# Moving the first weight transfers of a one-layer hybrid encoder to ScalarE's DMA queue

## The chip, the cores and the metric

The kernel runs as one program on the 8 cores of one Trainium2 chip. Every core works on its own 128 prompt tokens and its own 16 sample tokens; no data passes between cores. The time is the device time of the slowest core in microseconds (us), as the median of several runs. One execution of the program was profiled; the profile shows the slowest core of that execution, and times in it count from the first instruction.

The engines are called TensorE (PE, with its weight loads as PEld), VectorE (DVE), ScalarE (ACT), GpSimd (POOL) and SyncE (SP). A name with a q behind it (SPq, ACTq) is the instruction stream that issues DMAs. DMA queue q1 is the one SyncE issues to, q10 the one ScalarE issues to.

## What is computed

One layer of a streaming encoder, for a prompt and for eight running streams. Cut to what matters here:

```
h    = rmsnorm(x, norm_mix)
proj = h @ w_in                      # q, k, v of attention; q, f, i, g of a gated recurrence
o_sb = rmsnorm(stick_breaking(q_sb, k_sb, v_sb), sb_gain)
o_hg = rmsnorm(hgrn2(q_hg, k_hg, i_hg, f_hg), hg_gain) * silu(g_hg)
x    = x + concat(o_sb, o_hg) @ w_out
qm   = rmsnorm(x, norm_mem_q) @ w_mq
x    = x + softmax(qm @ mem_k.T * scale) @ mem_v @ w_mo
x    = x + square(relu(rmsnorm(x, norm_ffn) @ w_ffn1)) @ w_ffn2
y    = rmsnorm(x, norm_final)
```

All arrays are float32. The model width is 1024, there are 1024 prompt tokens, 8 attention heads of 64, 4 recurrence heads of 128, and 256 memory tokens.

## The kernel before

**Tiling.** The 1024 input features are eight blocks of 128 (kb = 0 to 7), one block on the 128 partitions at a time. Each core loads 1040 token columns (T) of x, one transfer of 520 KB for each kb, into `xs`. Weights come in units of 1024 columns (512 KB) from a table `UNITS`; the first six are K0, K1, V0, V1, V2, V3, then Q0, K2 and so on. They land in `raw_a`, which has three places (raw 0, 1 and 2); `raw_of` says which unit uses which place, and a load into a place waits until the unit that had it is used up (`load_unit`).

**Split products.** The products over all tokens are made of three matmuls each (`three`, lines 712 to 714): high half of the weights times high half of the tokens, high times low, low times high. So x and the wide weights are each split in two: ScalarE copies the high half (for x in `xsplit`, scaled by the norm's gain; for weights in `cut_hi_unit` or `k_lead`), and VectorE subtracts it from the original to get the low half (`xsplit`, `cut_lo_unit`, `k_lead`). The norm's divisor is applied to the result later, so matmuls begin before the sum of squares is known.

**The start.** TensorE first runs 20 warm-up products. Then, for each kb, `xsplit` makes the products of block kb of K0 and `second` those of block kb of K1, each for three column groups of tokens (352, 352 and 336): 18 matmuls for each kb in all, into six banks of PSUM. After the last kb come the first half of the first V tile, the ones-product that sums the squares (`xnorm`, line 835), and the rest of the V tiles. The squares are made by ScalarE (`xsq`) and added up by VectorE (line 1496); TensorE's line 835 waits for the last addition.

**The order.** The order of all engines' work is one list, made by `schedule()`: each engine walks through `STEPS` and does its part of each step, so a step that waits on an engine holds every later step of that engine. The weight columns of K0 and K1 come in parts: columns 0 to 127 of both units (one transfer of 128 KB, issued by ScalarE's queue at the start), columns 128 to 383 of both (256 KB, issued by SyncE's queue between x block 0 and x block 1), and columns 384 to 1023 of each unit (two transfers of 320 KB, issued by SyncE's queue behind x block 2). SyncE's queue also issues all of x, a table of constants and the later units.

**Cross-attention.** Much later, after the four products of w_mq (`own_product`, MQ units 0 to 3), TensorE makes the scores against the memory keys. Function `scores(b)` made heads 2b and 2b+1 (line 1086); `scores(0)` stands ahead of the last MQ product, then come four products for the sample tokens (line 1123), which wait for VectorE's query of head 3 (line 1680), and then `scores(1)`. VectorE takes the maximum of each group (line 1685) in the order 0, 2 (sample), 1.

Of the kernel before, what the change touches and what calls it, by code (L numbers as in the profile page):

```python
# [24 lines left out]
P = 128  # L25
# [119 lines left out]
def schedule():  # L145
# [9 lines left out]
    steps += [("warm",), ("k_lead", 0), ("xsplit", 0), ("second", 0), ("k_lead", 1), ("xsplit", 1), ("second", 1)]  # L155
    for kb in range(2, KB):
# [6 lines left out]
        steps += [("second", kb), ("xsq", kb - 2)]  # L163
# [118 lines left out]
def build(nc, a, o):  # L282
    ctx = ExitStack()
    with ctx:
# [26 lines left out]
        w_hi = [sb(f"w_hi{i}", [UW], F32R) for i in range(SLOTS)]  # L311
        w_lo = [sb(f"w_lo{i}", [UW], F32R) for i in range(SLOTS)]
# [233 lines left out]

        def load_lead(eng, n):

            c = K_LEADS[n]
            eng.dma_start(raw_a[:, 0:2, c], a["w"][0:2, :, c].rearrange("u p c -> p u c")).then_inc(S[f"kf_in{n}"], 16)  # L550
# [158 lines left out]
        def _(pe):  # L709
# [93 lines left out]
            def xsplit(kb):  # L803

                if kb < len(K_LEADS):
                    pe.wait_ge(S["kf_lo"], 2 * kb + 1)
                elif kb == K_FIRST // P:
                    wait_cut(pe, UNIT["K", 0])
# [8 lines left out]
            def second(kb):  # L817

                if kb < len(K_LEADS):
                    pe.wait_ge(S["kf_lo"], 2 * kb + 2)  # L820
                elif kb == K_FIRST // P:
                    wait_cut(pe, UNIT["K", 1])
# [260 lines left out]
            def scores(b):  # L1083
                for h in (2 * b, 2 * b + 1):
                    pe.wait_ge(S["mq_out"], h + 1)
                    last = pe.matmul(PS[:, 2 + b, h % 2 * NMEM:(h % 2 + 1) * NMEM], cq[:, h, 0:OWN], mkT[:, h, :],
                                     start=True, stop=True)
                last.then_inc(S["cr_z"], 1)

            for h in range(HEADS):  # L1090
# [3 lines left out]
                else:  # L1094
                    if h == 3:
                        pe.wait_ge(*evacuated(("MV", 1, 1)))
                        pe.wait_ge(*normed(("MK", HEADS - 1, 0)))
                        scores(0)
# [21 lines left out]
            pe.wait_ge(S["cr_pad"], 1)  # L1120
            pe.wait_ge(S["mq_out"], HEADS)
# [4 lines left out]
            scores(1)  # L1126
# [54 lines left out]
        def _(act):  # L1181
            load_lead(act, 0)
            act.preload_act_table_set("natural_log_exp_and_others")
# [4 lines left out]
            def xsplit(kb):  # L1188
                act.wait_ge(S["landed_gains"], 16)
                act.wait_ge(x_in[kb], 16)  # L1190
                for t0, t1 in x_parts(kb):
                    act_(H[:, kb, 0, t0:t1], xs[:, kb, t0:t1], ACT.Copy, "x_hi", scale=gain(G_MIX, kb))

            def k_lead(n):
                act.wait_ge(S[f"kf_in{n}"], 16)
                for i in range(2):
                    act_(w_hi[i][:, K_LEADS[n]], raw[i][:, K_LEADS[n]], ACT.Copy, "kf_hi")

# [275 lines left out]
        def _(dve):  # L1474
# [9 lines left out]
            def k_lead(n):  # L1484
                c = K_LEADS[n]
                for i in range(2):
                    dve.wait_ge(S["kf_hi"], 2 * n + i + 1)
                    dve.tensor_tensor(w_lo[i][:, c], raw[i][:, c], w_hi[i][:, c].bitcast(F32),
                                      ALU.subtract).then_inc(S["kf_lo"], 1)
# [314 lines left out]
```

## Time and profile before

| what | value |
|---|---|
| median of 3 runs | 475.11 us (474.61 to 475.34) |
| the profiled execution, its own time | 474.45 us |
| its span, first to last instruction | 472.6 us (cores: 471.3 to 472.6) |
| granted TensorE clock, mean | 0.996 to 0.999 of 2.4 GHz on all cores |
| TensorE busy | 459.3 us (97%) |
| VectorE, ScalarE, GpSimd busy | 188.2, 182.5 and 67.9 us |
| DMA | 73.21 MB, 155 GB/s over the span |

The busy share of TensorE leaves some 13 us of the span in which it did nothing. The timeline view lists instructions in order of time, merged where equal ones follow each other, with the idle time of the engine ahead of a row and what ended it. The wait view adds up those idle times by what ended them. The DMA view gives queues and issues in a stretch.

### The profile page before, as it was taken

To read this page: it belongs to the slowest core of one execution; us is meant where nothing else is said; L and a number is where in the kernel's file an instruction comes from. 1 tells how busy PE (TensorE), PEld (TensorE's weight loads), DVE (VectorE), ACT (ScalarE), POOL (GpSimd) and SP (SyncE) were. 2 spreads that over 40 slices of the span, in tenths; PEclk is the share of its full clock that TensorE was granted. 3 is DMA by queue.
4 is the path that set the end of the run, shared out by engine and by line. 5 is a ranking of instruction groups with operands and counts; after the bars stand their busy time and mean duration, and the time that the engine had idled before them with its cause. 6 is when DMAs were issued, how large, how long until landed. Compare 5 with 4: busy or idle time off the path is not lost.

```text
span 472.6 us, 8101 instructions; the slowest of 8 cores (471.3 to 472.6 us)
## 1 busy us (share of the span) xinstructions
PE 459.3 (97%) x3443; PEld 421.8 (89%) x3443; DVE 188.2 (40%) x303; ACT 182.5 (39%) x341; POOL 67.9 (14%) x98
## 2 busy tenths in 40 slices
PE   7899999999999999999999989999999999999994
PEld 7887888698988999978887989997999999999994
DVE  2787000085857975384575554115211111000001
ACT  3974211375686857444342446224411111001011
POOL 0002100021112221400121222210311111000000
PEclk9999999999999999999999999999999999999998
DMA  7956231012212112171011348999999899998101
GB/s 165 307 182 161 84 136 44 23 48 90 69 46 90 47 43 91 46 222 46 4 43 46 100 168 254 331 310 311 328 305 336 294 260 259 277 277 256 45 1 50
DMA packets 21796, 73.21 MB, mean 155 GB/s; under 512 B 2544, under 2 KB 4144, under 8 KB 21760
## 3 DMA queue, kind: packets, MB, share of 16 engines
q1 hardware_dynamic: 18832, 65.48, 44.2%
q0 software_dynamic: 1984, 6.72, 5.1%
q8 instruction: 27, 0.44, 0.4%
q10 hardware_dynamic: 944, 0.50, 0.4%
q14 instruction: 9, 0.07, 0.1%
HBM read 69.90 MB, written 2.75 MB: 154 GB/s over the span
## 4 chain that ended last, share of the span: by engine, by line
PE 87%; DMA 4%; DVE 4%; ACT 2%; issue 1%; SPq 0%; DVEq 0%; ACTq 0%
PE PS L725 38%; PE PS L762 7%; PE PS L763 6%; PE PS L764 6%; PE PS L712 6%; PE PS L713 6%; PE PS L714 6%; DMA sbuf_raw_a<-w 2%; DMA sbuf_xs<-xT 2%; PE PS L902 2%; PE PS L869 2%; PE PS L757 2%; PE PS L887 2%; PE PS L979 1%; ACT sbuf_lf L1186 1%
## 5 line engine op out<-in xcount | busy, mean ns | idle before, releaser
L712 PE MATMUL PS<-sbuf_H,sbuf_w_hi 128*128 128x352 f32 (+1 forms) x192 | 63.6, 331 | 4.0 <-DVE sbuf_H L1480 4.0
L713 PE MATMUL PS<-sbuf_H,sbuf_w_hi 128*128 128x352 f32 (+1 forms) x192 | 61.8, 322 | 0.0
L714 PE MATMUL PS<-sbuf_H,sbuf_w_lo 128*128 128x352 f32 (+1 forms) x192 | 61.7, 321 | 0.0
L725 PE MATMUL PS<-sbuf_hc,sbuf_raw 128*128 128x144 f32 x476 | 59.4, 286 | 0.1
L725 PEld LDWEIGHTS PS<-sbuf_hc,sbuf_raw 128*128 128x128 f32 x476 | 58.8, 190 | 0.3 <-ACT sbuf_hc L1186 0.3
L725 PE MATMUL PS<-sbuf_u,sbuf_raw 128*128 128x144 f32 x416 | 51.3, 286 | 0.0
L725 PEld LDWEIGHTS PS<-sbuf_u,sbuf_raw 128*128 128x128 f32 x416 | 51.1, 190 | 0.0
L712 PEld LDWEIGHTS PS<-sbuf_H,sbuf_w_hi 128*128 128x128 f32 x192 | 36.1, 188 | 8.5 <-issue 5.9
L714 PEld LDWEIGHTS PS<-sbuf_H,sbuf_w_lo 128*128 128x128 f32 x192 | 36.2, 189 | 0.0
L713 PEld LDWEIGHTS PS<-sbuf_H,sbuf_w_hi 128*128 128x128 f32 x192 | 36.2, 188 | 0.0
L1186 ACT ACTIVATE sbuf_sqc<-sbuf_h_own 128x144 f32<-128x144 f32 x24 | 7.7, 323 | 73.3 <-DVE sbuf_h_own L1717 58.5
L468 DVE TENSOR_TENSOR sbuf_w_lo<-sbuf_raw_a,sbuf_w_hi 128x1024 fp32r<-128x1024 f32 (+1 forms) x19 | 22.8, 1203 | 27.3 <-ACT sbuf_w_hi L461 27.3
L1186 ACT ACTIVATE sbuf_V<-PS,sbuf_r_tok 128x512 f32<-128x512 f32 x16 | 10.9, 686 | 56.5 <-PE PS L764 55.3
L762 PE MATMUL PS<-sbuf_w_hi,sbuf_H 128*128 128x512 f32 x80 | 32.5, 406 | 0.0
L764 PE MATMUL PS<-sbuf_w_hi,sbuf_H 128*128 128x512 f32 x80 | 31.5, 393 | 0.0
L763 PE MATMUL PS<-sbuf_w_lo,sbuf_H 128*128 128x512 f32 x80 | 31.4, 393 | 0.0
L1714 DVE TENSOR_TENSOR sbuf_t<-sbuf_t,sbuf_Rc 128x288 f32<-128x288 f32 x16 | 7.3, 458 | 56.8 <-ACT sbuf_t L1186 56.8
L1186 ACT ACTIVATE sbuf_t<-PS 128x288 f32<-128x288 f32 x16 | 6.6, 412 | 54.1 <-PE PS L725 54.1
L1186 ACT ACTIVATE sbuf_E<-sbuf_E 128x1024 f32<-128x1024 f32 (+1 forms) x27 | 26.7, 987 | 1.8 <-DVE sbuf_E L1533 1.2
L1717 DVE TENSOR_TENSOR sbuf_h_own<-PS,sbuf_h_own 128x144 f32<-128x144 f32 x8 | 2.5, 308 | 59.9 <-PE PS L725 59.9
L725 PE MATMUL PS<-sbuf_h_own,sbuf_raw_a 128*128 128x144 f32 x192 | 25.5, 286 | 0.0
L725 PEld LDWEIGHTS PS<-sbuf_h_own,sbuf_raw_a 128*128 128x128 f32 x192 | 24.8, 190 | 0.6
(276 smaller groups left out, 850.5 us busy)
## 6 DMA issues: line engine op xcount, KB each, us to landing
sbuf_raw<-w SPq DMA_DIRECT2D x65, 512.0 KB, 8.1
sbuf_raw_a<-w SPq DMA_DIRECT2D x49, 512.0 KB, 5.4
sbuf_xs<-xT SPq DMA_DIRECT2D x8, 520.0 KB, 12.0
sbuf_xm<-memT POOLq DMA_DIRECT2D x1, 1024.0 KB, 9.9
sbuf_raw_a<-w SPq DMA_DIRECT2D x2, 320.0 KB, 10.9
sbuf_h_own<-xT POOLq DMA_DIRECT2D x1, 576.0 KB, 6.4
sbuf_sk<-sk POOLq DMA_DIRECT2D x1, 512.0 KB, 6.8
sbuf_sv<-sv POOLq DMA_DIRECT2D x1, 512.0 KB, 7.8
```

The source lines that it names most:

```text
L468: dve.tensor_tensor(w_lo[SLOT[u]][:, c], raw[raw_of(u)][:, c], w_hi[SLOT[u]][:, c].bitcast(F32), ALU.subtract).then_inc(S["cut_lo"], 1)
L712: pe.matmul(out, w[0], x[0], start=first, stop=False)
L713: pe.matmul(out, w[0], x[1], start=False, stop=False)
L714: return pe.matmul(out, w[1], x[0], start=False, stop=last)
L725: last = pe.matmul(out, raw[raw_of(u)][:, b * P:(b + 1) * P], x[:, first + n, :], start=first + n == 0, stop=first + n == (of or len(block ...
L757: last = pe.matmul(PS[0:x16.shape[-1], bank, :], x16, w[:, cols], start=kb == n == 0, stop=kb == KB - 1 and n == 1)
L762: pe.matmul(out, hi, w_h[:, cols], start=kb == 0, stop=False)
L763: pe.matmul(out, hi, w_l[:, cols], start=False, stop=False)
L764: last = pe.matmul(out, lo, w_h[:, cols], start=False, stop=kb == KB - 1)
L869: even = pe.matmul(z_of(j)[:, keys], Q[0:HD, p, 0:OWN], KeyT[0:HD, p, keys], start=True, stop=True)
L887: last = pe.transpose(PS[:, bank, b * P:(b + 1) * P], E[j % 2][:, (4 * n + b) * P:(4 * n + b + 1) * P], ident)
L1186: act.activation(out, in_, f, **kw).then_inc(S[done], 1)
```

## The change

- ScalarE's queue now issues all columns of K0 and K1, always both units in one transfer (`load_both`): columns 0 to 127 (128 KB) and 128 to 383 (256 KB) at the beginning, columns 384 to 639 (256 KB) behind its three copies of x block 0, columns 640 to 1023 (384 KB) behind its three copies of x block 1. SyncE's queue keeps x, the constants and the units from V0 on.
- The copies and subtractions of these columns are made for both units at once, so `w_hi` and `w_lo` become one tensor each. The step "cut K0" now stands for columns 384 to 639 of both units and comes behind x block 2 as before; "cut K1" stands for columns 640 to 1023 of both and comes behind x block 4. TensorE waits for them ahead of kb 3 and kb 5.
- V0 is cut behind x block 7 instead of x block 6, and some squares move with it.
- `raw_of` changes: V0 goes to raw 2 and its load waits for nothing; V1 goes to raw 0, V2 to raw 1 and V3 to raw 2. The loads of V1 and V2 wait until both K cuts are done.
- In the cross-attention, the score of head 2 goes ahead of the sample products.

The diff, cut to its core:

```diff
-    return (0, 1, 0, RAWS_CUT, 1)[CUT[u]] if CUT[u] < 5 else (CUT[u] + 1) % RAWS_CUT
+    return (0, 1, RAWS_CUT, 0, 1, RAWS_CUT)[CUT[u]] if CUT[u] < 6 else (CUT[u] + 1) % RAWS_CUT
...
-        if kb == 2:
-            cut("K", 0)
-            cut("K", 1)
-        if kb == KB - 2:
+        if kb in (2, 4):
+            cut("K", kb // 2 - 1)
+        if kb == KB - 1:
             cut("V", 0)
...
+K_RESTS = (slice(3 * P, 5 * P), slice(5 * P, UW))
...
-                sp.wait_ge(S["cut_lo"], CUT[before] + 1)
+                sp.wait_ge(S["cut_lo"], max(CUT[before] + 1, len(K_RESTS)))
...
-                if kb == 1:
-                    load_lead(sp, 1)
                 sp.dma_start(xs[:, kb, :], a["xT"][kb]).then_inc(x_in[kb], 16)
-                if kb == 2:
-                    load_unit(sp, FIRST_TWO[0])
-                    load_unit(sp, FIRST_TWO[1])
...
+            def score(h):
...
             pe.wait_ge(S["cr_pad"], 1)
+            score(2)
             pe.wait_ge(S["mq_out"], HEADS)
...
-            scores(1)
+            score(3).then_inc(S["cr_z"], 1)
...
             load_lead(act, 0)
+            load_lead(act, 1)
...
+                if kb < len(K_RESTS):
+                    load_both(act, K_RESTS[kb], landed[kb])
```

The first place is ScalarE from the last copy of x block 0 to the copies of the K columns. In the rows below, `sbuf_H` written from `sbuf_xs` is the high half of x, and `x_in1` and the like say that an x block has landed. Before:

```order
L1186 ACTIVATE sbuf_H<-sbuf_xs,sbuf_gains 128x336
L1186 ACTIVATE sbuf_w_hi0<-sbuf_raw_a 128x256 [waits kf_in1]
L1186 ACTIVATE sbuf_w_hi1<-sbuf_raw_a 128x256
L1186 ACTIVATE sbuf_H<-sbuf_xs,sbuf_gains 128x352 [waits x_in1,landed_gains]
L1186 ACTIVATE sbuf_H<-sbuf_xs,sbuf_gains 128x352
L1186 ACTIVATE sbuf_H<-sbuf_xs,sbuf_gains 128x336
L1186 ACTIVATE sbuf_H<-sbuf_xs,sbuf_gains 128x1040 [waits x_in2,landed_gains]
L461 ACTIVATE sbuf_w_hi0<-sbuf_raw_a 128x640 [waits landed0]
L461 ACTIVATE sbuf_w_hi1<-sbuf_raw_a 128x640 [waits landed1]
```

The same place of ScalarE after the change:

```order
L1187 ACTIVATE sbuf_H<-sbuf_xs,sbuf_gains 128x336
L557 DMA sbuf_raw_a<-w 128x2x256
L1187 ACTIVATE sbuf_w_hi<-sbuf_raw_a 128x2x256 [waits kf_in1]
L1187 ACTIVATE sbuf_H<-sbuf_xs,sbuf_gains 128x352 [waits x_in1,landed_gains]
L1187 ACTIVATE sbuf_H<-sbuf_xs,sbuf_gains 128x352
L1187 ACTIVATE sbuf_H<-sbuf_xs,sbuf_gains 128x336
L557 DMA sbuf_raw_a<-w 128x2x384
L1187 ACTIVATE sbuf_H<-sbuf_xs,sbuf_gains 128x1040 [waits x_in2,landed_gains]
L468 ACTIVATE sbuf_w_hi<-sbuf_raw_a 128x2x256 [waits landed0]
```

Two DMA issues now stand in ScalarE's row of copies, the second right ahead of the copy of x block 2, and only 256 columns of each K unit are copied behind it.

The second place is ScalarE around x blocks 6 and 7 and the cut of V0, the copy of 128x1024 into `sbuf_w_hi`. Before:

```order
L1186 ACTIVATE sbuf_H<-sbuf_xs,sbuf_gains 128x1040 [waits x_in6,landed_gains]
L461 ACTIVATE sbuf_w_hi2<-sbuf_raw_a 128x1024 [waits landed0]
L1186 ACTIVATE sbuf_sq<-sbuf_xs 128x1040 [waits x_acc]
L1186 ACTIVATE sbuf_H<-sbuf_xs,sbuf_gains 128x1040 [waits x_in7,landed_gains]
L1186 ACTIVATE sbuf_sq<-sbuf_xs 128x1040 [waits x_acc]
L461 ACTIVATE sbuf_hi3<-sbuf_raw_a 128x1024 [waits landed2]
```

The same place after the change:

```order
L1187 ACTIVATE sbuf_H<-sbuf_xs,sbuf_gains 128x1040 [waits x_in6,landed_gains]
L1187 ACTIVATE sbuf_H<-sbuf_xs,sbuf_gains 128x1040 [waits x_in7,landed_gains]
L468 ACTIVATE sbuf_w_hi<-sbuf_raw_a 128x1024 [waits landed2]
L1187 ACTIVATE sbuf_sq<-sbuf_xs 128x1040 [waits x_acc] x2
L468 ACTIVATE sbuf_hi3<-sbuf_raw_a 128x1024 [waits landed0]
```

The copy of x block 7 has moved ahead of V0's cut and of a square; VectorE's order moves in the same way.

The third place is TensorE behind the last MQ product. Before (`mq_out` counts the queries that VectorE has finished):

```order
L725 MATMUL PS<-sbuf_hc,sbuf_raw14 128x144 x7
L1123 MATMUL PS<-sbuf_cmk,sbuf_cq 32x256 [waits mq_out,cr_pad,cr_in]
L1123 MATMUL PS<-sbuf_cmk,sbuf_cq 32x256 x3
L1086 MATMUL PS<-sbuf_mkT,sbuf_cq 128x256 [waits mq_out] x2
L1133 MATMUL PS<-sbuf_cst,sbuf_cp 128x128 [waits cr_p]
```

The same place after the change:

```order
L729 MATMUL PS<-sbuf_hc,sbuf_raw14 128x144 x7
L1085 MATMUL PS<-sbuf_mkT,sbuf_cq 128x256 [waits mq_out,cr_pad,cr_in]
L1123 MATMUL PS<-sbuf_cmk,sbuf_cq 32x256 [waits mq_out]
L1123 MATMUL PS<-sbuf_cmk,sbuf_cq 32x256 x3
L1085 MATMUL PS<-sbuf_mkT,sbuf_cq 128x256 [waits mq_out]
L1133 MATMUL PS<-sbuf_cst,sbuf_cp 128x128 [waits cr_p]
```

One of the two scores behind the sample products now stands ahead of them.

## Rows read from the trace of the kernel before

**Rows 1.** The page, chain that ended last: share of the span by engine.

```profile
PE 87%; DMA 4%; DVE 4%; ACT 2%; issue 1%; SPq 0%; DVEq 0%; ACTq 0%
```

**Rows 2.** Waits of TensorE, whole span: us in total, times, longest us.

```profile
PE PS L712 <- DVE sbuf_H L1480: 4.0, 4, 1.2
...
PE PS L712 <- DVE sbuf_w_lo L468: 1.2, 1, 1.2
...
PE PS L1123 <- DVE sbuf_cq L1680: 0.5, 1, 0.5
```

**Rows 3.** Timeline of TensorE, start to 39 us: start, us, instruction, idle before.

```profile
13.00 0.40 PE L712 MATMUL PS<-sbuf_H,sbuf_w_hi 128*128 128x352 f32 x1 [0.72 <-DVE sbuf_H L1480]
...
19.98 0.40 PE L712 MATMUL PS<-sbuf_H,sbuf_w_hi 128*128 128x352 f32 x1 [1.03 <-DVE sbuf_H L1480]
...
31.31 0.32 PE L714 MATMUL PS<-sbuf_H,sbuf_w_lo 128*128 128x336 f32 x1
32.65 0.43 PE L712 MATMUL PS<-sbuf_H,sbuf_w_hi 128*128 128x352 f32 x1 [1.02 <-DVE sbuf_H L1480]
...
35.61 0.39 PE L762 MATMUL PS<-sbuf_w_hi,sbuf_H 128*128 128x512 f32 x1
...
38.39 1.91 PE L835 MATMUL PS<-sbuf_sq,sbuf_cst 128*128 128x352 f32 x6
```

**Rows 4.** Timeline of ScalarE in the same stretch.

```profile
11.65 2.75 ACT L1186 ACTIVATE sbuf_H<-sbuf_xs,sbuf_gains 128x352 fp32r<-128x352 f32 x4 [1.32 <-DMA sbuf_xs<-xT]
...
17.34 1.16 ACT L1186 ACTIVATE sbuf_H<-sbuf_xs,sbuf_gains 128x1040 fp32r<-128x1040 f32 x1 [0.39 <-DMA sbuf_xs<-xT]
...
27.84 1.06 ACT L461 ACTIVATE sbuf_w_hi<-sbuf_raw_a 128x1024 fp32r<-128x1024 f32 x1 [2.82 <-DMA sbuf_raw_a<-w]
...
29.77 1.15 ACT L1186 ACTIVATE sbuf_H<-sbuf_xs,sbuf_gains 128x1040 fp32r<-128x1040 f32 x1
```

**Rows 5.** Timeline of VectorE in the same stretch.

```profile
14.44 1.30 DVE L1480 SCALAR_TENSOR_TENSOR sbuf_H<-sbuf_xs,sbuf_gains,sbuf_H 128x1040 fp32r<-128x1040 f32 x1 [0.61 <-ACT sbuf_H L1186]
...
18.54 1.30 DVE L1480 SCALAR_TENSOR_TENSOR sbuf_H<-sbuf_xs,sbuf_gains,sbuf_H 128x1040 fp32r<-128x1040 f32 x1 [1.33 <-ACT sbuf_H L1186]
...
31.30 1.30 DVE L1480 SCALAR_TENSOR_TENSOR sbuf_H<-sbuf_xs,sbuf_gains,sbuf_H 128x1040 fp32r<-128x1040 f32 x1
...
34.80 2.58 DVE L1496 TENSOR_TENSOR sbuf_sq<-sbuf_sq 128x1040 f32<-128x1040 f32 x2
```

**Rows 6.** Timeline of the issuing streams: an issue on ScalarE's, two on SyncE's.

```profile
0.74 0.49 ACTq L550 DMA_DIRECT2D sbuf_raw_a<-w  x1
...
3.09 2.42 SPq L567 DMA_DIRECT2D sbuf_raw_a<-w  x2
```

**Rows 7.** DMA view: queues at 3.0 to 3.5 us; packets at 7 to 9.

```profile
q1 hardware_dynamic: 32, 0.05, 150.6%
q10 hardware_dynamic: 95, 0.04, 30.0%
...
DMA packets 249, 0.39 MB, mean 194 GB/s; under 512 B 18, under 2 KB 201, under 8 KB 249
```

**Rows 8.** The page, part 6: issues over the whole span, median us to landing.

```profile
sbuf_raw_a<-w SPq DMA_DIRECT2D x49, 512.0 KB, 5.4
```

**Rows 9.** A stretch: us, busy of the engines, granted clock, DMA share, GB/s.

```profile
9.00:25.00 16.00, 14.04 (x86) 13.57 (x87) 12.59 (x17) 13.45 (x17) 0.00 (x0) 1.00 0.97 306
```

**Rows 10.** Timeline of TensorE and VectorE at the scores, 323 to 327 us.

```profile
323.67 0.64 PE L1123 MATMUL PS<-sbuf_cmk,sbuf_cq 128*32 128x256 f32 x8 [0.49 <-DVE sbuf_cq L1680]
324.24 1.13 PE L1086 MATMUL PS<-sbuf_mkT,sbuf_cq 128*128 128x256 f32 x4
...
325.21 0.60 PE L1133 MATMUL PS<-sbuf_cst,sbuf_cp 128*128 128x128 f32 x4
...
325.41 0.69 DVE L1685 TENSOR_REDUCE sbuf_small<-PS 128x2 f32<-128x512 f32 x1 [0.43 <-PE PS L1086]
...
326.88 0.44 PE L1133 MATMUL PS<-sbuf_cst,sbuf_cp 128*128 128x128 f32 x2 [0.18 <-DVE sbuf_cp L1694]
```

More of the change, by code:

```diff
@@ L153, in group @@
         steps.append(("group", x))
-    steps += [("warm",), ("k_lead", 0), ("xsplit", 0), ("second", 0), ("k_lead", 1), ("xsplit", 1), ("second", 1)]
-    for kb in range(2, KB):
+    steps.append(("warm",))
+    for kb in range(KB):
+        if kb < len(K_LEADS):
+            steps.append(("k_lead", kb))
         steps.append(("xsplit", kb))
-        if kb == 2:
-            cut("K", 0)
-            cut("K", 1)
-        if kb == KB - 2:
+        if kb in (2, 4):
+            cut("K", kb // 2 - 1)
+        if kb == KB - 1:
             cut("V", 0)
-        steps += [("second", kb), ("xsq", kb - 2)]
+            steps.append(("xsq", KB - 4))
+        steps.append(("second", kb))
+        if kb >= 2 and kb != KB - 2:
+            steps.append(("xsq", kb - 2))
     cut("V", 1)
@@ L310, in build @@
         xo = h_own
-        w_hi = [sb(f"w_hi{i}", [UW], F32R) for i in range(SLOTS)]
-        w_lo = [sb(f"w_lo{i}", [UW], F32R) for i in range(SLOTS)]
+        w_hi_a, w_lo_a = (sb(x, [SLOTS, UW], F32R) for x in ("w_hi", "w_lo"))
+        w_hi = [w_hi_a[:, i, :] for i in range(SLOTS)]
+        w_lo = [w_lo_a[:, i, :] for i in range(SLOTS)]
         raw_a = sb("raw_a", [RAWS_A, UW])
@@ L544, in build, with load_both @@
         EL = small[:, 16:24]
+        def load_both(eng, c, done):
+            eng.dma_start(raw_a[:, 0:2, c], a["w"][0:2, :, c].rearrange("u p c -> p u c")).then_inc(done, 16)
         def load_lead(eng, n):
-            c = K_LEADS[n]
-            eng.dma_start(raw_a[:, 0:2, c], a["w"][0:2, :, c].rearrange("u p c -> p u c")).then_inc(S[f"kf_in{n}"], 16)
+            load_both(eng, K_LEADS[n], S[f"kf_in{n}"])
         def store_rows(eng, n):
@@ L805, in xsplit @@
                 if kb < len(K_LEADS):
-                    pe.wait_ge(S["kf_lo"], 2 * kb + 1)
-                elif kb == K_FIRST // P:
-                    wait_cut(pe, UNIT["K", 0])
+                    pe.wait_ge(S["kf_lo"], kb + 1)
+                elif kb in (3, 5):
+                    wait_cut(pe, FIRST_TWO[kb // 2 - 1])
                 for g, (t0, t1) in enumerate(FEATS):
@@ L1082, in _ @@
                 mixed(c, True).then_inc(S["wo_done"], 1)
[L1083 to L1088, printed above, removed]
+            def score(h):
+                pe.wait_ge(S["mq_out"], h + 1)
+                return pe.matmul(PS[:, 2 + h // 2, h % 2 * NMEM:(h % 2 + 1) * NMEM], cq[:, h, 0:OWN], mkT[:, h, :],
+                                 start=True, stop=True)
             for h in range(HEADS):
@@ L1097, in _ @@
                         pe.wait_ge(*normed(("MK", HEADS - 1, 0)))
-                        scores(0)
+                        score(0)
+                        score(1).then_inc(S["cr_z"], 1)
                     last = own_product(out, UNIT["MQ", h], range(KB), hc)
@@ L1192, in xsplit @@
                     act_(H[:, kb, 0, t0:t1], xs[:, kb, t0:t1], ACT.Copy, "x_hi", scale=gain(G_MIX, kb))
+                if kb < len(K_RESTS):
+                    load_both(act, K_RESTS[kb], landed[kb])
             def k_lead(n):
                 act.wait_ge(S[f"kf_in{n}"], 16)
-                for i in range(2):
-                    act_(w_hi[i][:, K_LEADS[n]], raw[i][:, K_LEADS[n]], ACT.Copy, "kf_hi")
+                x, hi, _ = both_units(K_LEADS[n])
+                act_(hi, x, ACT.Copy, "kf_hi")
             def xsq(kb):
@@ L1484, in k_lead @@
             def k_lead(n):
[L1485 to L1489, printed above, removed]
+                x, hi, lo = both_units(K_LEADS[n])
+                dve.wait_ge(S["kf_hi"], n + 1)
+                dve.tensor_tensor(lo, x, hi.bitcast(F32), ALU.subtract).then_inc(S["kf_lo"], 1)
             def xsq(kb):
```

29 lines of the change are left out of this document (13 added, 16 removed).

## The prediction, made before the changed kernel ran

> **What bounds the kernel now.** I read the chain that ended last first: TensorE holds 87% of it [rows 1], so only time that TensorE spends waiting can be won. The wait view says where that is. Over the whole span TensorE waits 4.0 us for the low halves of x, in four pieces, then once 1.2 us for a weight cut and once 0.5 us for a query [rows 2]. The 1.2 us piece is far from the change. The four pieces are all in the start, and behind them TensorE runs without a wait of note until the late stages, so a microsecond won in the start should reach the end: whatever the other engines do in between, they do it on TensorE's results.
>
> In the timeline the starts are seen one by one [rows 3]. The products of kb 1 start at 13.00, those of kb 3 at 19.98, those of kb 7 at 32.65, and the first V product at 35.61. One kb takes 2.87 us: the last matmul of kb 6 starts at 31.31, 71 matmuls after 19.98, so 0.160 us each, times 18. Each of the three waits has its own cause in the rows of ScalarE and VectorE:
> - kb 1 waits for x block 1, which lands at 11.65 [rows 4]; its copy, its low half and the hand-over end at 13.00.
> - kb 3 waits for x block 3, which lands at 17.34, behind 640 KB of K columns in the same queue [rows 4]; the low half runs from 18.54 to 19.84 [rows 5].
> - kb 7 waits for a copy that starts only at 29.77, because ScalarE stood from 25.0 to 27.84 waiting for V0, whose cut came ahead of it in its order [rows 4]. The low half then starts at 31.30 [rows 5].
>
> **The change, part by part.**
>
> *The V0 cut behind x block 7.* Block 7 is queued ahead of V0 in SyncE's queue, so it is there by 27.84 at the latest. Even then its copy (1.15) and low half (1.30) are done by 30.3. The third wait goes, and it is not replaced, as long as kb 7 starts after 30.4.
>
> *Lead columns on ScalarE's queue.* x block 0 no longer runs alone ahead of the 256 KB. That may make it later, but TensorE stood idle for 0.72 us ahead of kb 1 [rows 3], so up to there it costs nothing. x block 1 has the same bytes ahead of it or beside it as before (constants of the gains, both leads, block 0), so I leave it at 11.65 and kb 1 at 13.00.
>
> *Two issues among ScalarE's copies.* An issue on ScalarE's stream took 0.49 us; on SyncE's, with a backlog, two took 2.42, so 1.2 each [rows 6]. The first stands where ScalarE waits for x block 1 anyway (1.32 us idle there [rows 4]) and is hidden; with a block 1 that lands sooner it would cost its 0.5. The second stands right ahead of the copy of x block 2, behind which are its low half and TensorE. Before, that low half ran from 14.44 to 15.74 [rows 5], and TensorE wanted it at 13.00 + 2.87 = 15.87: there is no slack. x block 2 also shares the DMA engines with the 256 KB issued before it, at most 256 KB at 306 GB/s [rows 9], 0.86 us. The two delays overlap, since ScalarE issues while the block lands. So kb 2 comes later by 0.4 to 1.2 us; I take 0.5, the single issue on the same stream, and kb 2 starts at 16.4.
>
> *x block 3.* Ahead of it now stand 256 KB of K columns instead of 640; the last 384 KB are issued about 13.2, and mostly come behind it. That is 384 KB at 306 GB/s, 1.25 us sooner. Against it stands the size of the pieces. At 7 to 9 us, when the 256 KB lead was moving in pieces of 1 KB (201 of 249 packets under 2 KB), 0.39 MB went at 194 GB/s [rows 7]: the 0.19 MB of large pieces would take 0.6 us at 306 GB/s, which leaves 1.4 us for 0.2 MB, twice what it takes in large ones. The new 256 KB are such pieces, so 0.7 us goes back. Block 3 lands 0.5 us sooner, kb 3 could start at 19.4, and TensorE is free at 16.4 + 2.87 = 19.3. From 19.4 on, five kb without a wait: 19.4 + 5 × 2.87 = 33.75, against 35.61. That is 1.85 us.
>
> *From both sides.* If block 3 comes no sooner, kb 3 starts at 19.98 and V at 34.3: 1.3 us. An issue that holds ScalarE for 1.2 us gives the same (kb 2 at 17.1, V at 17.1 + 6 × 2.87 = 34.3). If nothing delays kb 2, V starts at 13.00 + 7 × 2.87 = 33.1: 2.5 us.
>
> *What is late next.* TensorE reaches the ones-product (38.39) 2.78 us behind the first V product [rows 3], and it waits for the last addition of squares, which ended at 37.38 [rows 5]. In VectorE's new order one 1.2 us low half goes ahead of V0's cut, while V0 itself, still the last of the same bytes, lands at about 27.8 again. The additions end at about 36.2, and the ones-product comes at 36.3 at the earliest: a gain of 2.1 us is the ceiling unless V0 is sooner. I take 1.8 for the start, near the middle of 1.3 and 2.1, and near the 1.85 that the steps give.
>
> *The units behind.* The load of V1 now waits for the second K cut, which follows block 4's low half, by my steps at 22 to 23. It has to be there for its copy behind V0's and two squares, at about 31 (27.84 + 3 × 1.06 [rows 4]); a load of a unit takes 5.4 us in the median [rows 8]. Q0's load moves behind V3's cut; TensorE uses it only after three V tiles. Both cost nothing. Copies for two units at once save ScalarE and VectorE under 0.1 us a time, beside waits; I count nothing.
>
> *The score.* TensorE idles 0.49 us ahead of the sample products, and two scores behind them take from 324.24 to 325.21, 0.48 each [rows 10]. One fits into the idle time. What comes next has to move too: TensorE's wait at 326.88 is for VectorE, and VectorE's chain to it waited 0.43 us for this very pair of scores [rows 10]. So 0.4 is won; if VectorE's chain didn't move, nothing.
>
> **The sum.** 1.8 + 0.4 = 2.2 us. The profiled execution took 474.45, so 472.25 for one like it; the median stands 0.66 above it, and 475.11 − 2.2 = 472.9.
>
> **A rule against it.** Packets of ScalarE's queue and of SyncE's moved in the same half microsecond, 95 beside 32 [rows 7]: one does not wait for the other. The Trainium skill, in "DMA: Bandwidth & Descriptors", section "Issuing engines are not separate DMA queues", says that transfers of all issuing engines run on the same 16 DMA engines and interleave, and that a second issuer saves only the time of issuing. By that rule nothing lands sooner, and what is left is the new place of V0's cut and the score; the first rival prices that.
>
> **The rivals.**
> - *Block 3 no sooner.* The K columns, in their small pieces, take as much from x as they did in its queue. For it: the packets above; against it: 384 KB have no need to move before block 3. The start gives 1.3, the sum 1.7: 473.4.
> - *All sooner.* Between 7 and 9 us the DMA engines moved 194 GB/s, later 306 [rows 7, 9]; a second queue may fill that. x blocks 1 to 3 and V0 land up to 0.8 sooner, and kb 1 to 7 run without a wait: 2.5 + 0.4, 472.2.
> - *Given back at the squares.* The small pieces (256 KB of 1 KB, 384 KB of 1.5 KB, perhaps 1.2 us more in all) delay everything behind, V0 among it. With V0 at 29.4 the additions end at 37.8 and TensorE gains only 0.5 in the start; with the score, 474.3.
> - *Slower: the last K columns starve.* They share with a backlog of five x blocks and V0, and ScalarE's order puts their copy ahead of the copy of x block 5. From their landing it takes about 4.6 us (copy 0.9 and square 1.0, estimated from the 1.06 for 1024 columns, copy 1.15, low half 1.3, hand-over [rows 4, 5]) until kb 5 may start. kb 5 must start by 27.4 for the gain not to be gone (35.61 + 0.4 − 3 × 2.87), so this decides from a landing at 22.8. Served in turn, packet for packet, they would land near 21; at 24.9, half-way from there to V0, the kernel is 2.1 us slower: 477.2. Against it: 95 packets beside 32 is no starving.
>
> **How the numbers follow.** The forecast has a chance of 0.50, block 3 no sooner 0.24, all sooner 0.08, given back 0.11, slower 0.07. About 0.2%, 0.95 us, is what a measurement of this kernel can tell from no change, so the first three are faster (0.82), the fourth counts as same (0.11), the last as slower (0.07). The range takes in the first two cases with their spread and reaches to the third and fourth: 472.0 to 474.3.
>
> **What would show it.** In the changed profile TensorE should have no wait ahead of kb 7, a wait of about 0.5 us ahead of kb 2, kb 3 starting between 19.3 and 20.0, the first V product between 33.3 and 34.3, and the ones-product 36.3 to 37.0 with at most a short wait for the additions. At the scores the wait for the query should shrink to under 0.1 us. I am wrong if ScalarE waits long for a K transfer in the middle of x, if kb 5 waits, or if V0 lands well after 28.

## The result, and the profile after

Every ratio below is of a kernel to the kernel before, run beside it on the same chip; executions in which a die of the chip ran at a lower clock throughout are left out of all numbers.

| kernel | median, us | ratio to before |
|---|---|---|
| before (6 runs) | 474.96 (474.55 to 475.34) | 1 |
| changed (6 runs) | 477.98 (477.14 to 478.73) | 1.006 [1.005, 1.0071] |

The change makes the kernel 3.0 us slower. The prediction had 472.9 with a range of 472.0 to 474.3, so it missed by 5 us and has the wrong sign. The profiled execution of the changed kernel took 477.14 us, with a span of 475.3 us on core 7, the slowest, against 472.6 before.

The wait view of TensorE, changed kernel (us in total, times, longest us):

```profile
PE PS L716 <- DVE sbuf_H L1483: 5.0, 2, 3.6
...
PE PS L716 <- DVE sbuf_w_lo L477: 1.2, 1, 1.2
...
PE PS L1133 <- DVE sbuf_cp L1695: 0.2, 1, 0.2
```

Four waits of at most 1.2 us each [rows 2] have become two, but one of them lasts 3.6. The wait of 0.5 for the query is gone. Timeline of TensorE in the start (start, us, instruction, idle before):

```profile
10.27 0.40 PE L716 MATMUL PS<-sbuf_H,sbuf_w_hi 128*128 128x352 f32 x1 [1.38 <-DVE sbuf_H L1483]
...
22.98 0.40 PE L716 MATMUL PS<-sbuf_H,sbuf_w_hi 128*128 128x352 f32 x1 [3.61 <-DVE sbuf_H L1483]
...
38.85 0.39 PE L766 MATMUL PS<-sbuf_w_hi,sbuf_H 128*128 128x512 f32 x1
...
41.62 1.91 PE L835 MATMUL PS<-sbuf_sq,sbuf_cst 128*128 128x352 f32 x6
```

The row at 22.98 is kb 3, which started at 19.98 before [rows 3]. TensorE was free for it at 19.37. Neither kb 1 nor kb 7 waits any more on this core. From kb 3 to the first V product it is 15.87 us, though five kb without a wait take 5 × 2.87 = 14.35: kb 3 to 7 were themselves slower.

Why kb 3 is late stands in ScalarE's timeline:

```profile
8.99 0.37 ACTq L557 DMA_DIRECT2D sbuf_raw_a<-w  x1
...
11.76 0.37 ACTq L557 DMA_DIRECT2D sbuf_raw_a<-w  x1
...
18.85 0.63 ACT L468 ACTIVATE sbuf_w_hi<-sbuf_raw_a 128x512 fp32r<-128x512 f32 x1 [3.99 <-DMA sbuf_raw_a<-w]
19.39 1.05 ACT L1187 ACTIVATE sbuf_sq<-sbuf_xs 128x1040 f32<-128x1040 f32 x1
20.35 1.15 ACT L1187 ACTIVATE sbuf_H<-sbuf_xs,sbuf_gains 128x1040 fp32r<-128x1040 f32 x1
...
24.95 0.84 ACT L468 ACTIVATE sbuf_w_hi<-sbuf_raw_a 128x768 fp32r<-128x768 f32 x1 [1.43 <-DMA sbuf_raw_a<-w]
...
30.78 1.04 ACT L468 ACTIVATE sbuf_w_hi<-sbuf_raw_a 128x1024 fp32r<-128x1024 f32 x1
```

I call the two transfers issued behind x blocks 0 and 1 the first rest (256 KB, columns for kb 3 and 4) and the last rest (384 KB, for kb 5 to 7). The leads are the two transfers at the beginning (columns 0 to 383). The first rest is issued at 8.99 and is there for ScalarE only at 18.85, 9.9 us later. The last one takes 13.2 us, from 11.76 to 24.95. Before, in SyncE's queue, the columns of both units for all of kb 3 to 7 were there by 15.25; the second of the two cuts:

```profile
15.25 0.74 ACT L461 ACTIVATE sbuf_w_hi<-sbuf_raw_a 128x640 fp32r<-128x640 f32 x1 [0.22 <-DMA sbuf_raw_a<-w]
```

The list of steps holds the copy of x block 3 behind the first rest's cut and a square, so that copy starts at 20.35 instead of 17.34 [rows 4], the 3.0 us that kb 3 is late. It doesn't wait for x block 3 itself. The DMA view of the stretch 2.6 to 2.8 us shows its issue under way, with the time from issue to landing:

```profile
sbuf_xs<-xT SPq DMA_DIRECT2D x1, 520.0 KB, 13.2
```

So the block had landed by about 15.8, some 1.5 us sooner than before. With its copy ahead of the cut, kb 3 would have waited for the first rest alone, whose low half VectorE made from 19.59 to 20.28. By that estimate kb 3 would have started at about 20.4: the late rest accounts for some 0.4 of the 3.0 us directly, and the fixed order behind it for the other 2.6. No run tried that order. V0's cut at 30.78 waits for nothing, where it stood 2.82 us before [rows 4].

What did the first rest do in those 9.9 us? The DMA view of the stretch 10 to 11 us shows one queue alone (packets, MB, share of 16 engines):

```profile
q1 hardware_dynamic: 82, 0.29, 90.8%
```

And the stretch 15 to 16 us shows both:

```profile
q1 hardware_dynamic: 70, 0.26, 76.7%
q10 hardware_dynamic: 70, 0.07, 20.1%
```

From 9 to 10 us ScalarE's queue moved the last 14 packets of the second lead, then nothing from 10 to 12 us, one packet from 12 to 13 and 15 from 13 to 14: about 4 us pass between the issue and the first packets. From 15 us on the two queues take turns, 70 packets to 70, 74 to 76, 88 to 86. But a packet of x is 4 KB and one of the first rest 1 KB, so beside x ScalarE's queue gets a fifth of the bytes (0.07 of 0.33 MB from 15 to 16 us) and at most a third (0.10 of 0.31 from 17 to 18). The Trainium skill, "DMA: Bandwidth & Descriptors", section "Queues, rings and completion order", says that each DMA engine goes round the queues that have work, a packet at a time. The 70 to 70 agree with that. The same page's "Specifications" give about 0.6 us to the first byte of such a queue; with x blocks waiting in the other queue it was some 4 us here, and the measurement decides.

The rest of the loss is TensorE's clock. The stretches of core 7 (us, busy of PE, PEld, DVE, ACT and POOL, granted clock, DMA share, GB/s):

```profile
20.00:23.00 3.00, 0.02 (x1) 0.06 (x1) 1.75 (x3) 3.00 (x4) 0.00 (x0) 1.00 0.98 220
23.00:26.00 3.00, 3.00 (x14) 3.00 (x15) 2.30 (x3) 1.57 (x3) 0.00 (x0) 0.73 0.92 322
26.00:30.00 4.00, 4.00 (x22) 4.00 (x22) 4.00 (x4) 4.00 (x5) 0.00 (x0) 0.78 0.37 91
```

The same stretches before, on core 1, the slowest:

```profile
23.00:26.00 3.00, 3.00 (x21) 3.00 (x20) 3.00 (x4) 2.02 (x3) 0.00 (x0) 1.00 1.03 339
26.00:30.00 4.00, 4.00 (x27) 4.00 (x26) 1.93 (x2) 2.16 (x3) 0.00 (x0) 1.00 0.51 202
```

Behind the 3.6 us of idling the granted clock is a mixture of the two levels (1.2 and 2.4 GHz), 0.73 and 0.78 in the mean; before, it was 1.00. Six of the eight cores idled 3.4 to 4.0 us ahead of kb 3, and all six fell below 0.8 in one of the stretches. Cores 2 and 3 idled 2.24 and 2.49 us and kept 1.00 there; core 3 has the shortest span of the eight, 472.7.

So the account of core 7 against the profile before (its slowest core, 1) is: kb 3 later, +3.0; kb 3 to 7 at the lower clock, 15.87 − 14.35 = +1.5; the wait of kb 7 gone, −1.3 (kb 3 to V took 35.61 − 19.98 = 15.63 before, 1.28 above 14.35); the wait of the query gone, −0.5. Together +2.7, which is the difference of the spans.

### The profile page after: what moved, and what is told of

The parts are those of the page before. It is cut to its first block, busy times and chain, and to the rows that moved or that the text cites. A ratio compares the mean times of both kernels' runs of the same rounds, so it can differ in the third digit from the quotient of the medians.

```text
span 475.3 us, 8097 instructions; the slowest of 8 cores (472.7 to 475.3 us)
## 1 busy us (share of the span) xinstructions
PE 461.5 (97%) x3443; PEld 424.1 (89%) x3443; DVE 188.1 (40%) x301; ACT 181.9 (38%) x339; POOL 68.1 (14%) x98
## 4 chain that ended last, share of the span: by engine, by line
PE 89%; DMA 4%; DVE 4%; ACT 2%; issue 1%; DVEq 0%; SPq 0%; ACTq 0%
PE PS L729 37%; PE PS L716 7%; PE PS L717 7%; PE PS L718 7%; PE PS L766 6%; PE PS L767 6%; PE PS L768 6%; DMA sbuf_raw_a<-w 2%; DMA sbuf_xs<-xT 2%; PE PS L902 2%; PE PS L869 2%; PE PS L761 2%; PE PS L887 2%; PE PS L979 1%; ACT sbuf_lf L1187 1%
## 5 line engine op out<-in xcount | busy, mean ns | idle before, releaser
L716 PEld LDWEIGHTS PS<-sbuf_H,sbuf_w_hi 128*128 128x128 f32 x192 | 36.7, 191 | 9.3 <-issue 7.7
L717 PEld LDWEIGHTS PS<-sbuf_H,sbuf_w_hi 128*128 128x128 f32 x192 | 36.8, 191 | 0.0
L477 DVE TENSOR_TENSOR sbuf_w_lo<-sbuf_raw_a,sbuf_w_hi 128x1024 fp32r<-128x1024 f32 (+2 forms) x19 | 22.9, 1203 | 29.1 <-ACT sbuf_w_hi L468 29.1
```

The source lines that it names most:

```text
L477: dve.tensor_tensor(lo, x, hi.bitcast(F32), ALU.subtract).then_inc(S["cut_lo"], 1)
L716: pe.matmul(out, w[0], x[0], start=first, stop=False)
L717: pe.matmul(out, w[0], x[1], start=False, stop=False)
```

## Experiments

The median stands beside that of the kernel before on the same chip.

### Which part of the change

**The two gains alone.** First the kernel before with only the new order of the scores:

```diff
+            score(2)
             pe.wait_ge(S["mq_out"], HEADS)
...
-            scores(1)
+            score(3).then_inc(S["cr_z"], 1)
```

> The kernel before with the score of head 2 ahead of the sample products, and nothing else. Theory: the 0.49 us wait ahead of the sample products is filled with a score of 0.48, VectorE's chain moves with it, and 0.4 us is won: 474.5 to 474.7. Rival: VectorE's chain does not move and the next wait (0.18 us before) grows by as much: 475.0, no change.

Measured 474.33 beside 474.83, ratio 0.9987 [0.9977, 0.9997]. The wait for the query is gone from the wait view. Then the kernel before with V0's cut behind x block 7 and nothing else:

```diff
-        if kb == KB - 2:
+        if kb == KB - 1:
             cut("V", 0)
+            steps.append(("xsq", KB - 4))
```

> The kernel before with V0's cut behind x block 7 instead of block 6, and nothing else. Theory: kb 7's wait of 1.0 us (1.2 with the hand-over) is gone and the ones-product that sums the squares takes nothing back, since the additions come 1.2 us sooner too: 473.7 to 474.0. Rival: the additions or the V cuts come late and take it back: 474.8 to 475.0.

Measured 473.82 beside 474.83, ratio 0.9983 [0.9974, 0.9993]. Its wait view has one wait less of the four in the start, and still the query's:

```profile
PE PS L715 <- DVE sbuf_H L1483: 3.5, 3, 1.6
...
PE PS L1126 <- DVE sbuf_cq L1683: 0.5, 1, 0.5
```

Both gains are real, so the rest of the change loses not 3 us but over 4.

**The queue of the rests.** The changed kernel, with both rests issued by SyncE behind x block 2:

```diff
                 sp.dma_start(xs[:, kb, :], a["xT"][kb]).then_inc(x_in[kb], 16)
+                if kb == 2:
+                    load_both(sp, K_RESTS[0], landed[0])
+                    load_both(sp, K_RESTS[1], landed[1])
...
-                if kb < len(K_RESTS):
-                    load_both(act, K_RESTS[kb], landed[kb])
```

> The changed kernel, but the last two K transfers (256 and 384 KB) are issued by SyncE's queue again, behind x block 2; everything else stays changed. Theory Q, the K pieces starve in ScalarE's queue beside the x blocks (they landed at 18.85 and 24.95 in the profile of the changed kernel): they land before 16 here, kb 3 starts at 19.5 to 20.0, kb 7 waits for nothing, the first V product starts near 34.3, and the time is 1.3 to 1.9 us below the kernel before, 473.1 to 473.7. Rival S, the new order of cuts and loads is at fault, whoever issues the transfers: it stays above the kernel before, 477 to 478.

Measured 474.08 beside 474.83, ratio 0.9985 [0.9969, 1.0]. Sizes, places of the cuts and order of the list are those of the changed kernel; only the queue and the moment of issue differ, and 0.75% is back. So the new order of cuts and loads isn't the loss; how the rests are issued is. The gain over before was expected to be a little larger, and its interval reaches 1.

**The clock.** The changed kernel, with ten products whose result is not used, ahead of kb 3, in the time in which TensorE waits:

```diff
+                    if kb == 3:
+                        for _ in range(10):
+                            pe.matmul(PS[:, 0, 0:P], S0[:, 0, :], S0[:, 1, :], start=True, stop=True)
```

> The changed kernel with 10 products of zeros ahead of kb 3, into a bank of PSUM that is not in use, so that TensorE is busy for about 3.3 us of its wait there. Theory C, the wait itself costs 3 us but it also costs TensorE its clock behind it (0.73 to 0.78 of full from 23 to 30 us on the slowest core of the profile, 0.5 to 0.6 on others): the clock stays at full and 1.2 to 1.8 us come back, 476.2 to 476.8. Rival W, the wait alone is the loss: 477.9 or a little more, since the products may end late.

Measured 476.86 beside 474.83, ratio 1.004 [1.0024, 1.0056]. In its profile kb 3 is as late as in the changed kernel (22.1 us in the mean of the cores, 22.0 there), and the clock stays. On core 7:

```profile
22.72 0.40 PE L716 MATMUL PS<-sbuf_H,sbuf_w_hi 128*128 128x352 f32 x1 [0.87 <-DVE sbuf_H L1486]
...
37.04 0.39 PE L766 MATMUL PS<-sbuf_w_hi,sbuf_H 128*128 128x512 f32 x1
```

```profile
23.00:26.00 3.00, 3.00 (x21) 3.00 (x20) 3.00 (x4) 3.00 (x5) 0.00 (x0) 1.00 0.95 304
```

From kb 3 to V it is 14.32 us, five kb at full clock, against 15.87. About a third of the net loss (0.2 of 0.6%; the intervals are 0.1 to 0.2% wide on either side) is the clock that fell behind the wait; the rest is the wait.

### Why the rests are late in ScalarE's queue

**The queue without the rest of the change.** The kernel before, with its two 320 KB transfers, in pieces of 2.5 KB, issued by ScalarE behind x blocks 0 and 1:

```diff
-                if kb == 2:
-                    load_unit(sp, FIRST_TWO[0])
-                    load_unit(sp, FIRST_TWO[1])
...
+                if kb < 2:
+                    load_unit(act, FIRST_TWO[kb])
```

> The kernel before, where only the two transfers of 320 KB (640 columns of one K unit each, pieces of 2.5 KB) are issued by ScalarE's queue, behind its copies of x blocks 0 and 1. Theory Q2: the queue alone makes the loss, and piece size changes only the share; packets are taken in turn, the first lands at 15.5 to 16.5, the second at 18 to 20, ScalarE holds the copy of x block 3 for both, kb 3 starts at 22 to 24 and TensorE's clock falls behind the wait: 477.5 to 480. Rival P: pieces of 1 KB are the trouble, and with 2.5 KB the transfers get 38% of the bytes and land by 15.5: 475 to 476.

Measured 480.78 beside 474.75, ratio 1.0124 [1.0102, 1.0145], the largest loss of all. kb 3 needs both transfers here. ScalarE's and TensorE's timelines of core 7:

```profile
17.84 0.74 ACT L461 ACTIVATE sbuf_w_hi<-sbuf_raw_a 128x640 fp32r<-128x640 f32 x1 [3.43 <-DMA sbuf_raw_a<-w]
20.20 0.74 ACT L461 ACTIVATE sbuf_w_hi<-sbuf_raw_a 128x640 fp32r<-128x640 f32 x1 [1.62 <-DMA sbuf_raw_a<-w]
...
24.43 0.63 PE L709 MATMUL PS<-sbuf_H,sbuf_w_hi 128*128 128x352 f32 x1 [5.38 <-DVE sbuf_H L1479]
```

The first is issued at 8.98, and in the stretch 9 to 12 us ScalarE's queue moves nothing, with 3 packets from 12 to 13, as in the changed kernel. The queue was idle here at the issue, where in the changed kernel it still moved a lead. So the late beginning comes neither from pieces of 1 KB nor from a transfer ahead in the same queue. All eight cores wait 4.3 to 5.6 us, and on each the granted clock is 0.50 to 0.54 in one of the stretches 23 to 26 and 26 to 30 us.

**A shorter backlog.** The changed kernel, with SyncE issuing an x block only when the third block ahead of it has landed:

```diff
+                if kb >= 3:
+                    sp.wait_ge(x_in[kb - 3], 16)
                 sp.dma_start(xs[:, kb, :], a["xT"][kb]).then_inc(x_in[kb], 16)
```

> The changed kernel, where SyncE issues x block n only when block n - 3 has landed, so that at most three are under way when ScalarE's queue gets its transfers. Theory B: the 4 to 5 us from the issue of the first rest to its first packets are the backlog of SyncE's queue that the DMA engines have taken on already; with three blocks under way they begin 2 to 3 us behind the issue, and the first rest lands at 14 to 16.5; kb 3 starts near 20.5 and the time is 474.5 to 476. Rival T: only the taking in turn counts, and the first packets come as late as before: 477 to 478, no change.

Measured 475.81 beside 474.75, ratio 1.0028 [1.0013, 1.0043]. The first rest is cut at 15.5 to 16.4 instead of 17.2 to 18.9, and kb 3 starts at 19.6 to 20.6. Its beginning is hardly sooner: issued at 9.05 on core 7, it has 3 packets from 12 to 13 us. What changed is its share afterwards; the stretch 14 to 15 us:

```profile
q10 hardware_dynamic: 139, 0.13, 52.5%
q1 hardware_dynamic: 38, 0.12, 50.4%
```

With SyncE's queue often empty, ScalarE's gets most of the turns. So the expected time came, but not for the expected reason: the transfer didn't begin 2 to 3 us behind its issue. The time isn't back because the last rest is still late. On core 7 it is issued at 11.87 and its cut starts at 23.13; kb 5 waits for what stands behind that cut:

```profile
23.13 0.85 ACT L468 ACTIVATE sbuf_w_hi<-sbuf_raw_a 128x768 fp32r<-128x768 f32 x1 [1.25 <-DMA sbuf_raw_a<-w]
...
27.95 0.40 PE L718 MATMUL PS<-sbuf_H,sbuf_w_hi 128*128 128x352 f32 x1 [1.55 <-DVE sbuf_H L1485]
```

On the other cores that wait for kb 5 (0.2 to 1.0 us), kb 5 comes 4.4 to 4.5 us behind that cut.

**All four at the beginning.** The changed kernel, with both rests issued by ScalarE right behind the leads:

```diff
             load_lead(act, 1)
+            load_both(act, K_RESTS[0], landed[0])
+            load_both(act, K_RESTS[1], landed[1])
```

> The changed kernel, with all four K transfers issued by ScalarE's queue at the beginning, none behind x. Theory Q2: what hurts is packets taken in turn, one from ScalarE's queue for one of 4 KB from SyncE's (70 beside 70 from 15 to 16 us in the profile of the changed kernel), plus 4 us from issue to first packet. Both leads and the first rest are then served beside x blocks 0 to 4; the first rest lands at 13 to 16 instead of 17.2 to 18.9, x is later for it, and the time comes out between the kernel before and the changed one: 475 to 477. Rival L: only the late issue (at 8 to 9 us, behind x block 0) hurts: the first rest lands before 13, kb 3 starts at 20 or before, and the time is 473.5 to 474.5.

Measured 473.97 beside 474.75, ratio 0.9984 [0.9968, 1.0001]. I had expected that the packets of 1 and 1.5 KB would hold up x for 475 to 477. They do hold up x, but only so that kb 2 waits 0.3 to 1.9 us on seven cores and kb 3 then hardly at all. Only on two cores does a cut wait for a rest (0.21 on core 2; 0.73 and 1.29 on core 3). So ScalarE's queue as such isn't the loss; the issue in the middle of x is.

**One place earlier.** The first rest as a third issue at the beginning, the last behind the copies of x block 0:

```diff
             load_lead(act, 1)
+            load_both(act, K_RESTS[0], landed[0])
...
-                if kb < len(K_RESTS):
-                    load_both(act, K_RESTS[kb], landed[kb])
+                if kb == 0:
+                    load_both(act, K_RESTS[1], landed[1])
```

> The changed kernel with both rests issued by ScalarE one place earlier: the first as a third issue at the beginning, the last behind the copies of x block 0. Theory (a transfer is slow if it is issued late, behind another queue's backlog, and fine if it is issued before that): the first rest lands by 15 to 16, TensorE doesn't wait 2 us for it, the ratio is 0.997 to 1.000 (473.3 to 474.8). The last rest, issued at about 9, lands at 18 to 21, in time. Rival (ScalarE's queue is slow whenever it is used beside SyncE's): the first rest lands past 17 as in the changed kernel, kb 3 starts at 22 or later, and the ratio is 1.003 to 1.006.

Measured 473.60 beside 474.62, ratio 0.9976 [0.9963, 0.9988]. ScalarE's timeline of core 7, on which the last rest is issued at 7.22:

```profile
14.58 0.62 ACT L468 ACTIVATE sbuf_w_hi<-sbuf_raw_a 128x512 fp32r<-128x512 f32 x1
...
19.12 0.83 ACT L468 ACTIVATE sbuf_w_hi<-sbuf_raw_a 128x768 fp32r<-128x768 f32 x1
```

Neither cut waits for its transfer. ScalarE's queue still has the first rest to move when the last is issued, and its packets don't stop: 68 to 73 in the stretch 12 to 13 us, 76 to 68 a us later. About there their mean size goes from 1 KB to over 1.3 KB (0.07 MB in 68 packets, then 0.10 in 76), so the last rest begins some 5 to 6 us behind its issue, and a late start of 4 us can't be seen. It has landed by 19.12, in time for kb 5, which can't start before 16.06 + 3 × 2.87 = 24.7 on this core (kb 2 starts at 16.06).

**Only the last rest on ScalarE's queue.** This is the transfer that the prediction's slower rival named. The first rest goes to SyncE, behind x block 2:

```diff
+                if kb == 2:
+                    load_both(sp, K_RESTS[0], landed[0])
...
-                if kb < len(K_RESTS):
-                    load_both(act, K_RESTS[kb], landed[kb])
+                if kb == 1:
+                    load_both(act, K_RESTS[1], landed[1])
```

> The changed kernel, with the first rest (256 KB, for kb 3 and 4) issued by SyncE behind x block 2, and only the last rest (384 KB, for kb 5 to 7) by ScalarE behind its copies of x block 1. The prediction's slower rival was about this transfer. If the loss is the first rest alone (theory): the last rest lands at 19 to 22, in time for kb 5, and the ratio is 0.997 to 1.000 (473.5 to 474.8). If the last rest starves beside the backlog as that rival says: it lands behind 22.8, kb 5 waits 1 us or more, and the ratio is 1.001 to 1.005 (475.3 to 477.2).

Measured 477.33 beside 474.62, ratio 1.0048 [1.003, 1.0066]: my theory that the first rest alone makes the loss fell. It is issued at 11.45 on core 2, where it is worst; in the stretch 16 to 17 us it moves 68 packets beside 99, and from 22 to 23 none. Two packets of it come only from 23 to 24:

```profile
q1 hardware_dynamic: 74, 0.27, 99.0%
q10 hardware_dynamic: 2, 0.00, 1.2%
```

Its cut, and kb 5:

```profile
24.31 0.85 ACT L468 ACTIVATE sbuf_w_hi<-sbuf_raw_a 128x768 fp32r<-128x768 f32 x1 [4.72 <-DMA sbuf_raw_a<-w]
...
28.75 0.63 PE L718 MATMUL PS<-sbuf_H,sbuf_w_hi 128*128 128x352 f32 x1 [3.75 <-DVE sbuf_H L1485]
```

On the eight cores the cut starts at 22.3 to 24.3 and kb 5 4.4 us later. The last rest by itself thus undoes the two gains and adds over 2 us (2.7 by the medians, 2.3 by the ratio, from three executions). In the changed kernel it delays kb 5 on one core only (core 2, 1.49 us): a kb 3 that is 2 to 3 us late gives it time.

### What is left to win

**The last rest behind x block 4, in SyncE's queue.** Here only 256 KB stand ahead of x block 3:

```diff
+                if kb in (2, 4):
+                    load_both(sp, K_RESTS[kb // 2 - 1], landed[kb // 2 - 1])
...
-                if kb < len(K_RESTS):
-                    load_both(act, K_RESTS[kb], landed[kb])
```

> The run with the last two K transfers in SyncE's queue, but the last one (384 KB) behind x block 4 instead of block 2. Theory: in one queue bytes land in the order of issue, so x block 3 lands 384 KB sooner, 1.2 us (at about 16.5 instead of 17.8 in the mean of the cores), kb 3 waits less than 0.4 us on every core, and the clock does not fall anywhere: 0.8 to 1.3 us below the run with both behind block 2, 472.9 to 473.4. Rival: the last K columns come late for kb 5 or the ones-product waits for the additions: no gain over that run, 474.2.

Measured 475.66 beside 474.75, ratio 1.0008 [0.9994, 1.0023], no gain. kb 3 no longer waits on seven cores, but kb 5 does on six, 0.9 to 1.5 us, for x block 5. ScalarE's and TensorE's rows of core 7, then a stretch:

```profile
23.58 1.17 ACT L1189 ACTIVATE sbuf_H<-sbuf_xs,sbuf_gains 128x1040 fp32r<-128x1040 f32 x1 [1.45 <-DMA sbuf_xs<-xT]
...
26.23 0.40 PE L718 MATMUL PS<-sbuf_H,sbuf_w_hi 128*128 128x352 f32 x1 [1.28 <-DVE sbuf_H L1483]
```

```profile
18.00:23.00 5.00, 5.00 (x33) 5.00 (x33) 4.92 (x5) 3.33 (x4) 0.00 (x0) 1.00 0.98 283
```

kb 5 starts no sooner than before (19.98 + 2 × 2.87 = 25.72). I read that as a limit of the bytes: with the DMA engines 98% busy, the same bytes have to come before kb 5 in whichever order, and a wait that is taken from kb 3 comes back there. Three of its eight cores had a granted clock of 0.69, 0.69 and 0.81 at 12.5 to 18 us, behind 1.92, 3.19 and 2.38 us of idling ahead of an early kb. The profiled execution, 474.07, is the fastest of eleven, and what made the others up to 2.6 us longer isn't known.

**The two gains together, and the leads.** First the kernel before with the scores and V0's cut (both diffs above):

> The kernel before with V0's cut moved and with the new order of the scores, nothing else: K columns and issues as before. Alone these two gave 0.9983 and 0.9987. If they lie on separate stretches of TensorE's path they add: ratio 0.997, 473.4 to 473.8. If the second is swallowed by what the first makes late: 0.998. No wait ahead of kb 7 and none of 0.5 us at the late query; kb 3 at about 20 as before. It would beat both kernels.

Then also the second lead issued by ScalarE at the beginning:

```diff
-                if kb == 1:
-                    load_lead(sp, 1)
...
             load_lead(act, 0)
+            load_lead(act, 1)
```

> The run before it in this list, with the second 256 KB lead too issued by ScalarE at the beginning, as the change does; the two 320 KB rests stay in SyncE's queue. If the leads cost nothing, as the prediction has it: the same as without, within 0.4 us. If the lead in small pieces beside x block 0 makes that block late, and TensorE with it: x block 0 lands later, kb 0 or kb 1 starts 0.5 to 1 us later on some cores, and the ratio goes to 0.998 to 1.0 (473.9 to 474.7).

Measured 473.48 and 473.45 beside 474.62, ratios 0.998 [0.9967, 0.9994] and 0.998 [0.996, 1.0]. In the profile of the first both waits are gone, ahead of kb 7 and for the query. Whether the two gains add up in the time isn't settled: 0.998 is what one of them gave alone, and the interval takes in the sum, 0.997, too. The leads cost nothing that the medians show. These two and the run one place earlier lie about a fifth of a per cent below before and can't be told apart; the interval of the run with the leads reaches 1.

## Why the prediction was wrong

**What failed.** The step is "Two issues among ScalarE's copies", together with "Block 3 lands 0.5 us sooner, kb 3 could start at 19.4". They price what the two transfers do to ScalarE (0.5 us) and to x (0.86 us), but not when the transfers themselves land. No number stands for the landing of the first rest: it was silently taken to be there for kb 3. It landed 9.9 us after its issue, and kb 3 started at 22.98. The prediction's own sign of being wrong came true: ScalarE waited 3.99 us for a K transfer in the middle of x. In the queue of before these columns had a place in line, ahead of x block 3; in a queue of their own they begin some 4 us late and then take turns with 4 KB packets in packets of 1 KB. ScalarE's fixed order then held the copy of x block 3 behind them. x block 3 itself landed some 1.5 us sooner, where 0.5 was forecast, but its copy could not start. For kb 3 that is 3.0 us later in place of 0.6 sooner.

**The slower rival** had the right mechanism and the right place for the last rest: "decides from a landing at 22.8", 4.6 us from landing to kb 5. With that rest alone in ScalarE's queue the cut began at 22.3 to 24.3, kb 5 came 4.4 us later, and the median was 477.3 where the rival said 477.2. That the two agree so well is in part luck: the rival had that time for a landing at 24.9, and the rest landed before; on core 2, the slowest, kb 5 to 7 then took 10.06 us instead of 8.61, which is the clock. I gave the rival 0.07 because "95 packets beside 32 is no starving". That row [rows 7] is from 3.0 to 3.5 us, when SyncE's queue had only begun and a late start can't be seen; and packets of a quarter of the size carry a quarter of the other queue's bytes even when they alternate. In the changed kernel the same thing bit earlier, at the first rest, which the rival left out.

**The clock** was in no step. Behind a wait of 3.6 us core 7 lost another 1.5 us; with the wait filled by products, the loss was a third smaller.

**The issues themselves** cost nothing: 0.37 us each, beside a copy. kb 2 had no wait of 0.5 on core 7; it started at 16.25, some 0.2 us behind 13.19 + 2.87. It had one of 0.52 on core 3, where ScalarE stood 0.88 us for x block 2, not for an issue. That TensorE was free for kb 3 at 19.37 where the prediction had 19.3 is in part luck, as kb 1 started 0.19 us later than forecast (13.19).

**The rival "Block 3 no sooner"** (473.4) didn't come about either: x block 3 was sooner, by about 1.5 us, and the first rest later. The rule of the Trainium skill that stood beside it, in "DMA: Bandwidth & Descriptors", section "Issuing engines are not separate DMA queues", agrees with the trace in that the transfers of both issuers interleave on the same DMA engines (70 packets each from 15 to 16 us, with 77% and 20% of the time of the 16 engines). But it was not only the time of issuing that changed: the columns landed later and x block 3 sooner, and the measurement decides.

**What held.** V0's cut behind x block 7 takes away the wait of kb 7 (0.9983 alone), the score is worth 0.5 (0.9987 alone, 0.4 foreseen), and the leads on ScalarE's queue cost nothing that the medians show. These steps together make the 473.5 that the kernel reaches without the rests' move. The further half a us of the forecast, from x block 3, no run here showed; with the last rest behind x block 4, kb 5 took it back. Two figures of the forecast's working are off by under 0.1 us and change nothing: 384 KB at 306 GB/s are 1.28 us, not 1.25, and the third rival's sum is 474.2, not 474.3.

## What to carry to other kernels

Price a transfer that moves to another queue by its own landing: issued beside another queue's backlog it began 3 to 4.5 us late here and then got a share by packets, so that small pieces got a small share of the bytes. In these runs it cost nothing where it was issued early, or where it stayed in line in the queue whose data it is needed with. Look also at what stands behind the transfer in an engine's fixed order: x block 3 was there and had to wait for it. And a stall of some us on TensorE is to be counted with the clock that can fall behind it, which a few products without use held here.

## What the runs showed of the hardware

- Between an issue on ScalarE's queue and its first packets passed 3 to 4.5 us when SyncE's queue had x blocks to move (8.99 to 12.5 or later, with a lead still moving until 10; 8.98 to 12 or later and 11.45 to 15 or later, with ScalarE's queue idle at the issue), also with a backlog of three blocks at most (9.05 to 12 or later). At the beginning the first lead, issued at 0.75, has its first packets at 2.0 to 2.5. What holds the late start isn't settled: no run varied it by itself.
- When both queues had work they took about the same number of packets: 70 and 70 in a us, with 1 KB beside 4 KB, gave 0.07 beside 0.26 MB. With pieces of 2.5 KB it was 44 to 46 packets, and 0.10 beside 0.11 MB.
- The last packets can trail: two packets 1 to 2 us behind the others made the last rest late on one core (core 2 of the run with only the last rest: 11 packets from 21 to 22 us, none from 22 to 23, two from 23 to 24).
